# Products of a zero tile into an unread PSUM bank, at five places where TensorE waits

**Trace summary.** How to read it: one execution, slowest core, us unless ns; L and a number is a source line. 1 busy time by engine, 2 the same in 40 slices (tenths; PEclk the granted TensorE clock), 3 DMA queues, 4 the chain that set the end, 5 groups by cost and what they waited for, 6 DMA issues and landing times.

```text
span 2008.3 us, 27435 instructions
## 1 busy us (share of the span) xinstructions
PE 1943.0 (97%) x11906; PEld 1718.9 (86%) x11906; DVE 1455.3 (72%) x1170; ACT 1138.0 (57%) x905; POOL 23.0 (1%) x19
## 2 busy tenths in 40 slices
PE   7999999999989999998999999999999999999996
PEld 7989999999987999987787887878878878788785
DVE  5485766647566666435888888888888888888885
ACT  4365454435442444334676766767667667676673
POOL 0012000000000000000000000000000000000000
PEclk9999999999999999997999999999999999999998
DMA  9533566555551565522898999989989999899891
GB/s 295 168 124 128 176 201 192 183 189 170 187 187 58 174 208 177 182 85 86 319 367 298 370 330 335 364 315 343 348 322 366 332 336 365 301 363 337 321 366 65
DMA packets 261744, 503.92 MB, mean 251 GB/s; under 512 B 7744, under 2 KB 106176, under 8 KB 261616
## 3 DMA queue, kind: packets, MB, share of 16 engines
q1 hardware_dynamic: 260976, 499.41, 70.9%
q0 software_dynamic: 496, 2.56, 0.4%
q10 hardware_dynamic: 144, 0.12, 0.0%
HBM read 501.01 MB, written 1.05 MB: 250 GB/s over the span
## 4 chain that ended last, share of the span: by engine, by line
PE 88%; DVE 5%; ACT 3%; issue 3%; DMA 0%; SPq 0%; ACTq 0%; DVEq 0%
PE ps L442 11%; PE ps L444 11%; PE ps L443 11%; PE ps L890 10%; PE ps L891 10%; PE ps L892 10%; PE ps L912 5%; PE ps L913 4%; PE ps L914 4%; ACT w_hi L1015 2%; PE ps L878 2%; DVE w_lo L1410 2%; PE ps L477 1%; PE ps L900 1%; PE ps L747 1%
## 5 line engine op out<-in xcount | busy, mean ns | idle before, releaser
L1410 DVE TENSOR_TENSOR w_lo<-raw,w_hi 128x2048 fp32r<-128x2048 f32 x474 | 1085.7, 2293 | 413.3 <-ACT w_hi L1015 411.6
L1015 ACT ACTIVATE w_hi<-raw 128x2048 fp32r<-128x2048 f32 x474 | 907.5, 1916 | 567.2 <-PE ps L444 299.5
L442 PE MATMUL ps<-ht_hi,w_hi 128*128 128x256 f32 x1344 | 382.0, 284 | 0.0
L444 PE MATMUL ps<-ht_hi,w_lo 128*128 128x256 f32 x1344 | 381.0, 284 | 0.0
L443 PE MATMUL ps<-ht_lo,w_hi 128*128 128x256 f32 x1344 | 381.0, 283 | 0.0
L890 PE MATMUL ps<-w_hi,xg_hi 128*128 128x512 f32 x896 | 362.9, 405 | 2.4 <-DVE xg_lo L1942 2.4
L891 PE MATMUL ps<-w_lo,xg_hi 128*128 128x512 f32 x896 | 356.8, 398 | 0.0
L892 PE MATMUL ps<-w_hi,xg_lo 128*128 128x512 f32 x896 | 354.9, 396 | 0.0
L442 PEld LDWEIGHTS ps<-ht_hi,w_hi 128*128 128x128 f32 x1344 | 258.5, 192 | 0.7 <-issue 0.7
L443 PEld LDWEIGHTS ps<-ht_lo,w_hi 128*128 128x128 f32 x1344 | 258.5, 192 | 0.1
L444 PEld LDWEIGHTS ps<-ht_hi,w_lo 128*128 128x128 f32 x1344 | 258.5, 192 | 0.0
(11 more groups left out here) (349 smaller groups left out, 2191.7 us busy)
## 6 DMA issues: line engine op xcount, KB each, us to landing
raw<-in_moe_w_gate SPq DMA_DIRECT2D x112, 1024.0 KB, 5.8
raw<-in_moe_w_up SPq DMA_DIRECT2D x112, 1024.0 KB, 5.8
raw<-in_moe_w_down SPq DMA_DIRECT2D x112, 1024.0 KB, 5.6
raw<-in_w_in SPq DMA_DIRECT2D x28, 1024.0 KB, 5.8
raw<-in_ret_w_in SPq DMA_DIRECT2D x24, 1024.0 KB, 5.3
raw<-in_w_gate_up SPq DMA_DIRECT2D x22, 1024.0 KB, 5.1
raw<-in_w_down SPq DMA_DIRECT2D x11, 1024.0 KB, 4.9
raw<-in_dense_w_gate SPq DMA_DIRECT2D x11, 1024.0 KB, 5.4
```

Source lines behind the costliest of these rows:

```text
L442: pe.matmul(out, w_hi, x_hi, start=start, stop=False, **kw)
L444: return pe.matmul(out, w_lo, x_hi, start=False, stop=stop, **kw)
L1015: act.activation(k.hi_slab(n), k.raw_slab(n), ACT.Copy).then_inc(k.sem["split_hi"], 1)
L1410: dve.tensor_tensor(k.lo_slab(n), k.raw_slab(n), k.hi_slab(n).bitcast(F32), ALU.subtract).then_inc(k.sem["split_lo"], 1)
```

**Timings so far.**

| | before |
|---|---|
| median of 3 runs | 2009.91 us (2007.73 to 2012.27) |
| profiled execution | 2009.67 us, span 2008.3 us |
| mean granted TensorE clock | 0.983 |
| TensorE busy | 1943.0 us (97%) |
| VectorE busy | 1455.3 us (72%) |
| ScalarE busy | 1138.0 us (57%) |
| chain that ended last, by engine | PE 88%, DVE 5%, ACT 3%, issue 3% |

**Task.**

```python
def moe_swiglu(h, w_router, w_gate, w_up, w_down):
    t = h.reshape(-1, d)
    logits = (t @ w_router).astype(jnp.float32)
    top_val, top_idx = lax.top_k(logits, TOP_K)
    top_w = jax.nn.softmax(top_val, axis=-1)
    gates = jnp.sum(jax.nn.one_hot(top_idx, N_EXPERTS) * top_w[..., None], axis=1)
    out = jnp.zeros_like(t)
    for e in range(N_EXPERTS):
        out = out + gates[:, e:e + 1] * swiglu(t, w_gate[e], w_up[e], w_down[e])

def second_block(...):
    ...
    return rms_norm(h, final_norm)
```

**Patch.** A helper `keep_busy` repeats `clear_banks` on one bank. It is called with 12 products before the turning of x, 20 behind it, 7 ahead of the row norm in the routing, 16 ahead of the first expert's gather, 8 behind that gather, and 24 behind the last give-back. Each starts as soon as TensorE reaches it in order; the semaphore waits behind it stay as they were. Nothing reads what they write.

```diff
+def keep_busy(k, pe, bank, n):
+
+    for _ in range(n):
+        clear_banks(k, pe, [bank])
+
@@ tensor_start
     pe.wait_ge(sem["zero_set"], 1)
+    keep_busy(k, pe, 7, 12)
     pe.wait_ge(sem["consts_landed"], 16)
     for i in range(0, KD, 2):
         pe.wait_ge(sem[f"x_landed{i // 4}"], 16)
...
         mm.then_inc(sem["x_turned"], 1)
+    keep_busy(k, pe, 7, 20)
     for j in range(12):
@@ tensor_route
     mm.then_inc(sem["logits_ready"], 1)
     pe.wait_ge(sem["x_added"], 20)
+    keep_busy(k, pe, 7, 7)
     tensor_norm_rows(k, pe, FFN1, 7, k.sq[:, 0, :])
@@ tensor_experts
+    if run == 0:
+        keep_busy(k, pe, 4, 16)
     pe.wait_ge(sem["pick_built"], run * (NE + 1) + 1)
     pe.wait_ge(sem["rows_ready"], 1)
     tensor_gather(k, pe, 0)
+    if run == 0:
+        keep_busy(k, pe, 4, 8)
     pe.wait_ge(sem["xg_lo"], run * (NE + 1) + 1)
...
     pe.wait_ge(sem["ye_lo"], run * NE + NE)
     tensor_give_back(k, pe, NE)
+    keep_busy(k, pe, 0, 24)
```

**Estimate beforehand.** Where the change acts, TensorE waits for others and then works at the lower clock. Start 1.5, routing net 4.5 and end 0 sum to 6 us off 2009.91, about 2004; predicted 2004.5 us, range 2000 to 2010.

**After the run.** The kernel needs nearly the same time, 0.42% less.

| | before | after |
|---|---|---|
| median | 2012.58 us, 8 runs (2007.73 to 2017.13) | 2004.36 us, 8 runs (2001.12 to 2009.33) |
| ratio | | 0.9958, 95% interval 0.9942 to 0.9974 |
| profiled execution | 2009.67 us, span 2008.3 us | 2001.12 us, span 1999.8 us |
| mean granted TensorE clock | 0.983 | 0.991 |
| TensorE busy | 1943.0 us | 1952.9 us |

The kernel became 0.42% faster: 8.2 us between the medians, and 5.2 to 11.7 us by the interval (2012.58 us times 0.0026 and 0.0058). With more runs the median before rose from 2009.91 to 2012.58 us. TensorE is busy 9.9 us longer and the kernel ends sooner. The 87 products stand at six calls, ahead of six waits.

A forecast was written before the change was run, and what follows sets the result against it.

The forecast's parts named there:

- The delay in the routing: Routing: the 7 fillers, 3.0 us at half clock from near 921.2, move the norm and VectorE's routing back about 1.2 us.
- two parts that were to cancel at the end: End: the 24 fillers delay TensorE's row norm up to 3.4 us; turns at full clock win back about what remains exposed.
- Fillers gain only by the clock that the next work meets: All places: fillers remove no wait, gain only if the clock is 2.4 GHz when real work comes, cost where they outlast it.
- Start, 1.5 us forecast: Turning of x and first slab: 20 fillers fit the 4.90 us wait; first products shrink by 1.8 us, 1.5 counted.
- Routing, net 4.5 us forecast: Routing: gather saves about 3.4 us, first products 2.4, the norm moves back about 1.2; net 4.5 us gained.
- The gather: Routing: the first expert's gather, at half clock from 933.11 to about 940.2, saves about 3.4 us.
- The first products: Routing: the first expert's products, at half clock from 942.56 to about 947.4, save 2.4 us.
- End, 0 forecast: After the last give-back: row norm up to 3.4 us later, about offset by turns at full clock; counted 0.
- The way to the other side: All places: zeros don't lift the clock, fillers overrun the waits and delay the end, 2024 us; slower given 0.07.

**Why the prediction was right, and where its terms were off.**

The forecast was 2004.5 us, a gain of 5.4 us on the 2009.91 us measured until then, from terms that add up to 6. The median is 2004.36 us, a gain of 8.2 us (5.2 to 11.7) on 2012.58. That the two times agree within 0.2 us is luck: the first three executions of the kernel before lay 2.7 us below its later median, and the gain was forecast too small by about as much. The mechanism held. The delay in the routing was forecast too large, and of the two parts that were to cancel at the end one did not come and the other came small.

**Main cause.** TensorE's clock was at 1.2 GHz (granted 0.50) while it gathered the first expert's rows and made that expert's first products, behind waits of 4.70 and 2.37 us. The products of zeros in and ahead of those waits bring it to 2.4 GHz before the work comes. From the squares of the norm to the first expert's give-back the time falls from 31.49 to 26.20 us. With the products of the routing alone the kernel took 2007.21 us, 0.9973 of before (0.9961 to 0.9984), and the stretch 26.09 us; with all 87 there but only 8 columns wide it took 2012.19 us, 0.9999 of before, and the stretch 31.48 us. So it is the work in them that counts and neither their number nor their place in the code. Which of the routing's three groups are needed was not tried: the 7 took 3.15 us, at the lower clock, and the 16 ran at full clock from their first on (3.61 us). The Trainium skill, TensorE: Matmul & The Clock Gate, section "What's actually happening", says that the throttled state is the default and that activity releases the throttle; the trace agrees, with the gather at 0.50 before and at 1.00 after.

**Fillers gain only by the clock that the next work meets: held.** The sixteen transposes of x fell from 3.65 us to 1.07 and 1.09, and the first slab's products started no sooner, since that is set by `w_lo`.

**Start, 1.5 us forecast: held in the trace.** The first slab takes 5.98 us instead of 7.58, and 5.98 again with the start's products alone; in three more kernels without working products there it took 7.94 to 8.53 us, so 1.6 us is the least it saves. In the time of the kernel with the start's products alone, 2010.41 us or 0.9994 of before (0.9982 to 1.0005), it can't be told from nothing.

**Routing, net 4.5 us forecast, 5.3 measured.** The gather was put at 3.4 us and gave 3.3 (7.12 us from its first product to the rounding behind it, now 3.83). The first products were put at 2.4 and gave 2.2 (7.95 to 5.71). The term that was mis-sized is the delay by the 7 products ahead of the row norm: forecast 1.2 us, measured 0.25 (from the squares to the pick 13.55 us before, 13.80 after). The norm's first product started 0.71 us behind the end of the sum of squares, where it had started 0.15 us behind it. That is 0.56 us, and not 1.2, because the 7 began 1.69 us after the first squares (919.52 against 917.83), where the forecast's 921.2 is 2.2 us after them, and took 2.94 us up to the norm. The norm's products took 0.68 us instead of 0.99, which won 0.31 of it back.

**End, 0 forecast: right in sum, wrong in its parts.** The forecast let the 24 products hold TensorE's row norm back by up to 3.4 us, and the turns at full clock pay for it. The first did not happen, and the second only in small part. The 24 ended 3.1 us behind the sum of squares, later than it, as forecast. But the row norm started 5.12 us after the last addition of squares began, and 4.75 with the 24 alone, against 4.56 to 4.96 in four kernels without working products there. With the 24 alone TensorE's next instruction came 0.82 us after the last of them, while VectorE needed 3.79 us from the sum to its first instruction behind the jump. The load of the count and the jump were thus not spent anew behind the products: they must have passed in good part while the array was still at them, which is concluded from these times and not seen in the trace. The Trainium skill, in "Architectural detail: the array is 16× 32×32, not 1× 128×128" of the same page, gives TensorE a queue of 64 instructions. By an estimate from that figure the 24 products fit in it, 48 instructions with their weight loads, and the 0.82 us agree with that. The row norm and the first four transposes ran at full clock and took 1.11 us instead of 1.96. But TensorE then waited 1.23 us for VectorE, and the last twelve took 2.82 us as before, at the lower clock. From the last addition of squares to the last output rows passed 10.31 us instead of 10.56. With the 24 alone the kernel took 2012.16 us, 0.9996 of before (0.9985 to 1.0008): they are of no measurable use.

**The way to the other side, zeros that don't lift the clock (2024 us): did not occur.** The 20 took 4.48 us, not 8.6, and the 24 took 6.56, not 10.3.

**The parts and the whole.** The three ratios of the parts multiply to 0.9963 (0.9994 x 0.9973 x 0.9996), within the interval of the whole. Of the 8.5 us between the two profiled spans 1.5 us lie in the expert loop, where the change places no products; the last section says what they are.

**What to carry to other kernels.**

Where TensorE waits several microseconds and then has a burst of short work on the critical path, fill the wait with wide products into an unread bank, and size them to end before the wait does at the clock that they will really get. Look first at what bounds the work behind: faster transposes ahead of a slab that isn't there bring nothing, nor does a warm clock that falls again before its work comes. To prove the cause, keep the instructions and empty them: here 8 columns instead of 512 took the gain away.

**What the runs showed that was not expected.**

The clock falls in places that no kernel here touches. In the expert loop TensorE waits 1.67 us before each expert's pick is turned, and after some of these waits, not all, the next few microseconds run at half clock. Windows of 5 us with a low clock there, before and then after:

```profile
960.00:965.00 5.00, 5.00 (x19) 3.97 (x19) 3.06 (x5) 2.27 (x3) 0.00 (x0) 0.66 0.85 304
1350.00:1355.00 5.00, 5.00 (x18) 3.87 (x19) 3.02 (x5) 2.24 (x3) 0.00 (x0) 0.66 0.82 311
1870.00:1875.00 5.00, 5.00 (x18) 3.97 (x17) 2.61 (x3) 2.50 (x4) 0.00 (x0) 0.75 0.65 242
```

```profile
1080.00:1085.00 5.00, 3.33 (x15) 2.34 (x14) 3.68 (x7) 1.57 (x4) 0.00 (x0) 0.82 0.78 269
1730.00:1735.00 5.00, 3.70 (x13) 2.90 (x14) 2.94 (x7) 2.24 (x3) 0.00 (x0) 0.68 0.95 355
```

Three of eight experts before, two after; three with the 8-column products, two in each of the other kernels. Each costs about 1.6 us: the first expert's end stood 8.01 us apart between the two traces, and the second's 6.41, with one such stretch after and none before in between. One stretch fewer accounts for the 1.5 us of the expert loop.

Which experts are hit is not drawn anew each time. In all four kernels without working products in the routing it was the first and the fourth (in two of them the eighth too); with the routing's products alone it was the first and the sixth, and in the kernel changed the second and the seventh. Whether the change moves these stretches, or saves one, one trace of each kernel can't show. The time with the routing's products alone leaves little for it: 5.4 us gained (3.2 to 7.8), where the routing's own stretch accounts for 5.3.

A longer stretch lies near 100 us. It was absent from the traces before and after, and there in those of all four experiments, whatever products they had. The window of 95 to 110 us before, and then with the 24 at the end alone, which up to there is the kernel before:

```profile
95.00:110.00 15.00, 14.88 (x108) 13.38 (x107) 9.90 (x15) 11.70 (x10) 0.00 (x0) 1.00 0.24 85
```

```profile
95.00:110.00 15.00, 14.88 (x49) 11.60 (x49) 3.69 (x6) 8.17 (x8) 0.00 (x0) 0.50 0.06 21
```

TensorE is busy for 14.88 us of 15 in both, at half the clock in one. From the first slab to the routing's squares passed 903.56 us before and 907.86 there, 4.3 us more, of which 0.4 lie in the first slab (7.94 us against 7.58). The short stretch that the kernel before has from 140 to 145 us (granted clock 0.70) is absent there, so the long one by itself costs more than this difference. The 4.3 us are half of what this change gains, and such stretches make it plausible that single executions before lay between 2007 and 2017 us. The one pair of profiled executions gave 8.5 us, close to the medians' 8.2, but neither of its traces has the long stretch; with it in one of them the pair could have been off by half the gain. The stretch between two marks around each edit doesn't depend on it. What brings the long stretch about stays open.
